# Attention in a sixteen-run tile order with rotary on GpSimd, five stage slots, raw gates: one change to an eight-core trunk-layer kernel

### Which function is being tuned?

```python
xm = rmsnorm(x) * (1 + scale1) + shift1
u, q, k, v, g_s, g_a = split(xm @ w_in)          # 1024 | 1024 | 256 | 256 | 2048 | 2048
y_ssm = ssm_branch(u)                            # bidirectional complex scan, GLU
q, k = rotary(q), rotary(k)                      # identity tables on context cores
o = attention(q * 128**-0.5, k, v, sink)         # 8 heads, window of 3 blocks + 256 cached keys + sink
merged = sigmoid(g_s) * (y_ssm @ w_ssm_o) + sigmoid(g_a) * (o @ w_attn_o)
x = x + gate1 * (merged @ w_out)
x = x + gate2 * conv_ffn(rmsnorm(x) * (1 + scale2) + shift2)
# outputs: final rmsnorm(x), context keys and values, final scan states
```

### Which lines change?

Four parts, in one step:

- *Mix.* Five stage tiles in place of three; the room comes from Ah and Bh (two tiles each in place of three, so their reuse waits for `y` of the round two before instead of three) and from `hfin`, which moves behind `um`. All stage tiles are copied with Identity; the gates are stored raw. The wait for the store of `hfin` moves from the end of mix to the end of SP's attention part.
- *Order in attention.* `by_tile` and `of_tokens`: within each block of 128 tokens the order is i, then j (eight runs of 16), where it was j, then i. vT, qT, kT and osrc are read or written with inner runs of 16 contiguous elements; the mask's rows and columns are permuted to match on the host.
- *Rotary on GpSimd.* Heads 1 to 7 are done by POOL (`pool_rope`: three tensor_tensor per head), ahead of its next weight loads. DVE keeps key heads 8 and 9 and head 0. The loads of z are issued after head 0's rotary sum.
- *Merge.* ACT takes the Sigmoid of the 96 gate tiles in place in `aux`, after the 24 GLU tiles; DVE's product waits for it.

```diff
-    NSG = 3
+    NSG = 5
...
-    hfin = tile("hfin_t", 2 * 64 * 5)
...
-    Ah = [tile("Ah%d" % i, GC * NJ, BF16) for i in range(3)]
-    Bh = [tile("Bh%d" % i, GC * NJ, BF16) for i in range(3)]
+    Ah = [tile("Ah%d" % i, GC * NJ, BF16) for i in range(2)]
+    Bh = [tile("Bh%d" % i, GC * NJ, BF16) for i in range(2)]
...
     um = [tile("um%d" % i, NTOK, BF16) for i in range(2)]
+    hfin_at = cur[0]
+    hfin = tile("hfin_t", 2 * 64 * 5)
@@ act_fills
             if is_v(nm, m):
-                to = vT3[:, m - 10, :].rearrange("p (j i) -> p i j", i=8)[:, t0 // NJ:(t0 + n_) // NJ, :]
-                e.activation(out=to, in_=ij(ps[:, :n_]), func=ACT.Identity).then_inc(*done("ev_act", ("vT", m, ti)))
-            e.activation(out=stage[i % NSG][:, :n_], in_=ps[:, :n_], func=ACT.Identity if nm == "wqk" else ACT.Sigmoid).then_inc(
+                to = by_tile(vT3[:, m - 10, :])[:, t0 // NJ:(t0 + n_) // NJ, :, :]
+                e.activation(out=to, in_=of_tokens(ij(ps[:, :n_])), func=ACT.Identity).then_inc(*done("ev_act", ("vT", m, ti)))
+            e.activation(out=stage[i % NSG][:, :n_], in_=ps[:, :n_], func=ACT.Identity).then_inc(
                 *done("ev_act", (nm, m, ti)))
@@ dve_scan (pe_y takes the same indices)
-        if r >= 3:
-            e.wait_ge(*at("ss_pe", ("y", rounds[r - 3][0], 2)))
-        e.tensor_tensor(out=Ah[r % 3], in0=Wd, in1=cosT, op=ALU.mult).then_inc(*done("ss_dve", ("Ah", r)))
-        e.tensor_tensor(out=Bh[r % 3], in0=Wd, in1=sinT, op=ALU.mult).then_inc(*done("ss_dve", ("Bh", r)))
+        if r >= 2:
+            e.wait_ge(*at("ss_pe", ("y", rounds[r - 2][0], 2)))
+        e.tensor_tensor(out=Ah[r % 2], in0=Wd, in1=cosT, op=ALU.mult).then_inc(*done("ss_dve", ("Ah", r)))
+        e.tensor_tensor(out=Bh[r % 2], in0=Wd, in1=sinT, op=ALU.mult).then_inc(*done("ss_dve", ("Bh", r)))
@@ sp_mix, its end
         e.wait_ge(*at("st_z", NG - 1))
-        e.wait_ge(*at("out_h", "all"))
...
+    def by_tile(t):
+        return t.rearrange("p (q i j) -> p i q j", i=8, j=16)
+
+    def of_tokens(t):
+        return t.rearrange("p i (q j) -> p i q j", j=16)
@@ sp_att
             if i >= 2:
-                e.wait_ge(*at("rope", (heads[i - 2], "sum")))
+                e.wait_ge(*at(rope_of(heads[i - 2]), (heads[i - 2], "sum")))
...
+        e.wait_ge(*at("out_h", "all"))
@@ pool_att
         e.dma_start(out=cv3, in_=din["cv"]).then_inc(*done("const_m", "all", by=16))
+        e.wait_ge(*at("rope", (0, "sum")))
         for k in range(8):
             e.dma_start(out=zsrc[:, k, :], in_=z_T[k * 128:(k + 1) * 128, :]).then_inc(*done("ld_z", "all", by=16))
...
+    def rope_of(h):
+        return "rope_p" if 1 <= h < 8 else "rope"
+
+    def pool_rope(e):
+        for h in range(1, 8):
+            i = heads.index(h)
+            P, Q = Pq[i % 2], Qq[i % 2]
+            e.wait_ge(*at("scaled", "s"))
+            e.wait_ge(*at("ld_p%d" % (i % 2), h))
+            e.tensor_tensor(out=P, in0=P, in1=ropeC, op=ALU.mult).then_inc(*done("rope_p", (h, "c")))
+            e.wait_ge(*at("ld_q%d" % (i % 2), h))
+            e.tensor_tensor(out=Q, in0=Q, in1=ropeS, op=ALU.mult).then_inc(*done("rope_p", (h, "s")))
+            e.wait_ge(*at("rope_p", (h, "s")))
+            e.tensor_tensor(out=by_tile(qT3[:, h, :]), in0=of_tokens(ij(P)), in1=of_tokens(ij(Q)), op=ALU.add).then_inc(
+                *done("rope_p", (h, "sum")))
@@ dve_rope_sum (key heads likewise)
-            to = qT3[:, h, :].rearrange("p (j i) -> p i j", i=8)
-            e.tensor_tensor(out=to, in0=P3, in1=Q3, op=ALU.add).then_inc(*done("rope", (h, "sum")))
+            e.tensor_tensor(out=by_tile(qT3[:, h, :]), in0=of_tokens(P3), in1=of_tokens(Q3), op=ALU.add).then_inc(*done("rope", (h, "sum")))
@@ pe_scores
         if qt == 0:
-            e.wait_ge(*at("rope", (h, "sum")))
+            e.wait_ge(*at(rope_of(h), (h, "sum")))
@@ dve_oT
-        to = ij(osrc[:, h, :])[:, :, qt * 16:(qt + 1) * 16].rearrange("p i j -> p j i")
-        e.tensor_copy(out=to, in_=out_oT(t).rearrange("p (j i) -> p j i", i=8)).then_inc(*done("at_dve", ("oT", t)))
+        to = ij(osrc[:, h, :])[:, :, qt * 16:(qt + 1) * 16]
+        e.tensor_copy(out=to, in_=out_oT(t).rearrange("p (i j) -> p i j", i=8)).then_inc(*done("at_dve", ("oT", t)))
@@ dve_att
                 dve_max(e, n)
-                if h < 7 and qt == 3:
-                    dve_rope_cos(e, h + 1)
-                if h < 7 and qt == 5:
-                    dve_rope_sin(e, h + 1)
-                if h < 7 and qt == 7:
-                    dve_rope_sum(e, h + 1)
@@ act_merge
+        for j, (nm, m, ti) in enumerate(mtiles):
+            n = TB[ti][1]
+            for i in (NG_ + 2 * j, NG_ + 2 * j + 1):
+                e.wait_ge(*at(aux_slot(i), i))
+                e.activation(out=aux[i % NST][:, :n], in_=aux[i % NST][:, :n], func=ACT.Sigmoid).then_inc(*done("gate", i))
@@ dve_merge
-                    e.wait_ge(*at(aux_slot(i + w), i + w))
+                    e.wait_ge(*at("gate", i + w))
@@ pool
         pool_att(e)
+        pool_rope(e)
         pool_weights(e, n_mix + NS, len(worder))
@@ kernel
+    nat = np.array([8 * (p % 16) + p // 16 for p in range(128)])
...
+        mask = np.ascontiguousarray(mask[nat].reshape(128, 8, 5, 128)[:, :, :, nat].reshape(128, 8, 640))
```

More of the change, by code:

```diff
@@ L345, in emit @@
     v3 = v_tm.rearrange("p (t c) -> p t c", c=256)
+    assert cur[0] <= hfin_at
     END = 229344
```

12 lines of the change are left out of this document (5 added, 7 removed).

### What did one profiled run look like?

The page is one execution under the profiler, slowest core; times in us unless marked ns, Lnnn a source line. Parts: engine busy times, 40 slices in busy tenths (PEclk is TensorE's granted clock), DMA queues, the critical chain, the costliest instruction groups (busy, mean ns, idle before and its releaser), DMA issues.

```text
span 2734.2 us, 39444 instructions; the slowest of 8 cores (2710.8 to 2734.2 us)
## 1 busy us (share of the span) xinstructions
PE 2223.4 (81%) x14354; PEld 1264.3 (46%) x14474; DVE 1525.5 (56%) x2337; ACT 705.7 (26%) x1183; POOL 95.9 (4%) x185
## 2 busy tenths in 40 slices
PE   0218988889989145479999699999999999999994
PEld 0114554555555133345555255555555555555552
DVE  3763687868877377755544745555555555111115
ACT  1214234434344144440011422222222222000000
POOL 0000000000000100000000000000000000000000
PEclk9758999989999567779999899999999999999997
DMA  9994687767877921037885233333333333633334
GB/s 166 222 226 96 136 172 176 180 149 174 181 166 163 212 59 39 20 100 203 215 232 167 60 62 62 62 62 62 62 62 62 62 62 74 167 62 57 63 64 164
DMA packets 112925, 327.17 MB, mean 120 GB/s; under 512 B 20960, under 2 KB 73568, under 8 KB 94944
## 3 DMA queue, kind: packets, MB, share of 16 engines
q0 software_dynamic: 26064, 169.95, 35.2%
q1 hardware_dynamic: 86672, 154.68, 18.0%
HBM read 427.54 MB, written 66.98 MB: 181 GB/s over the span
## 4 chain that ended last, share of the span: by engine, by line
PE 67%; DVE 15%; DMA 8%; issue 5%; ACT 2%; SPq 1%; another core or an unknown queue 1%; DVEq 1%; ACTq 0%
PE psum L1636 27%; PE psum L1719 14%; PE psum L710 8%; PE psum L1433 6%; DMA sg_T<-stage 4%; PE psum L1454 3%; PE psum L1458 3%; PE psum L766 2%; DVE qT L1228 2%; DVE osrc L1353 1%; DMA Qq<-qk_T 1%; DMA mmask_f<-mmask 1%; DMA kTo<-stage 1%; DVE x L1774 1%; PE psum L1318 1%
## 5 line engine op out<-in xcount | busy, mean ns | idle before, releaser
L1636 PE MATMUL psum<-xm,wbuf 128*128 128x512 bf16 (+1 forms) x4047 | 742.1, 343 | 9.1 <-DVE accA L1675 4.7
L1636 PEld LDWEIGHTS psum<-xm,wbuf 128*128 128x128 bf16 x4128 | 404.4, 98 | 347.0 <-issue 8.1
L710 PE MATMUL psum<-xm,wbuf 128*128 128x480 bf16 (+1 forms) x2112 | 423.2, 359 | 17.1 <-ACT stage L733 15.6
L1719 PE MATMUL psum<-act,wd 128*128 128x480 bf16 (+1 forms) x2112 | 380.9, 344 | 0.0
L710 PEld LDWEIGHTS psum<-xm,wbuf 128*128 128x128 bf16 x2112 | 210.2, 101 | 202.8 <-issue 48.7
L1719 PEld LDWEIGHTS psum<-act,wd 128*128 128x128 bf16 x2112 | 206.7, 98 | 174.0
L1524 DVE SCALAR_TENSOR_TENSOR x<-psum,modv,x 128x384 f32<-128x384 f32 (+1 forms) x192 | 75.5, 435 | 348.2 <-PE psum L1719 265.8
L733 ACT ACTIVATE stage<-psum 128x480 f32<-128x480 f32 x132 | 71.4, 541 | 280.6 <-PE psum L710 159.2
L1651 ACT ACTIVATE accB<-psum,convb_f,convw_f 128x1280 f32<-128x1280 f32 x44 | 62.3, 1417 | 310.6 <-PE psum L1636 310.6
L1433 PE MATMUL psum<-msrc,wbuf 128*128 128x480 bf16 (+1 forms) x768 | 138.6, 344 | 2.0 <-DVE msrc L1554 2.0
L1651 ACT ACTIVATE accA<-psum,convb_f,convw_f 128x1280 f32<-128x1280 f32 x44 | 62.4, 1417 | 265.9 <-PE psum L1636 263.9
(11 more groups left out here) (257 smaller groups left out, 2985.8 us busy)
## 6 DMA issues: line engine op xcount, KB each, us to landing
wbuf<-wmod POOLq DMA_DIRECT2D x48, 1024.0 KB, 13.3
wbuf<-wupa POOLq DMA_DIRECT2D x22, 1024.0 KB, 8.2
wbuf<-wupb POOLq DMA_DIRECT2D x22, 1024.0 KB, 8.1
wd<-wdown POOLq DMA_DIRECT2D x32, 704.0 KB, 6.3
sg_T<-stage SPq DMA_DIRECT2D x64, 240.0 KB, 5.0
aux<-sg_T SPq DMA_DIRECT2D x64, 240.0 KB, 3.8
x_t<-xT SPq DMA_DIRECT2D x4, 2560.0 KB, 68.5
x<-xT SPq DMA_DIRECT2D x16, 640.0 KB, 30.6
```

What stands on the lines that cost most here:

```text
L710: mm = e.matmul(ps[:, :n_], lhsT=wv[:, k, mi * 128:(mi + 1) * 128], rhs=xm3[:, k, t0:t0 + n_], start=(k == 0), stop=(k == 15))
L1636: mm = e.matmul(psum[:, base + t0:base + t0 + n], lhsT=wv[w][:, k, mi * 128:(mi + 1) * 128], rhs=xm2v[:, k, t0:t0 + n], start=(k == 0), st ...
L1719: mm = e.matmul(banks[ti][:, :n], lhsT=wv[:, k, :], rhs=act3[:, half * 22 + k, t0:t0 + n], start=(half == 0 and k == 0), stop=(half == 1 a ...
```

### How fast was the old version?

| | |
|---|---|
| median of 3 runs | 2734.85 us (2734.69 to 2758.21) |
| the profiled execution's own time | 2735.81 us |
| its span (slowest core, core 4) | 2734.2 us, so 1.6 us lie outside the span |
| spans of cores 0 to 7 | 2730.4, 2716.1, 2728.5, 2714.3, 2734.2, 2712.0, 2724.3, 2710.8 us |
| granted TensorE clock, cores 0 to 7 | 0.913 to 0.918 |
| PE, DVE, ACT, POOL busy, share of the span | 81%, 56%, 26%, 4% |
| chain that ended last, by engine | PE 67%, DVE 15%, DMA 8%, issue 5%, ACT 2% |

### Did it help?

Faster: a run takes 5.8% less time than it did.

The ratio of the changed kernel to the one before is 0.9421 (95% interval 0.9292 to 0.9551): faster. A later group of runs of the same kernel gave 0.9413 (0.9382 to 0.9444). The four runs of the first group have a median of 2644.12 us (2576.03 to 2879.85) against 2746.53 (2734.69 to 2820.7) beside them; the high ones of both kernels are runs in which the cores of one die had a lower granted clock, and the ratio leaves them out. The profiled execution took 2576.03 us, with a span of 2574.4 us (core 7) and, as before, 1.6 us outside it. The six runs of the changed kernel that the two ratios compare lie at 2576.0 to 2591.7. Forecast: 2614.

The account below looks back on a forecast made before the run. PE was taken to bound mix and merge, a PE-DVE-ACT loop attention; 39 + 0.5 + 14 + 55 + 12 = 120.5 us off 2735.8 gives 2615.3, 2614 at the runs' median. Range 2578 to 2676; forecast's own 2590 to 2640.

Parts of the forecast that it names:

- Mix (-39 forecast): Mix: five stage slots remove 34 us of PE holes, 5 given back to DVE waits, higher clock 10: -39 us.
- Rival A: Mix: DMA engines set the pace, five stores in flight land no faster than three; no gain, 2653 us; chance 0.12.
- A term I put at nothing: Mix: fewer ACT table loads and the dense vT write lie beside PE work, counted as 0 us.
- End of mix (-0.5): End of mix: the wait for hfin, 0.5 us behind the wait for z, goes: -0.5 us.
- Start of attention (-14): Before the first tile: rotary sums 4.3 us shorter for heads 8 and 0, head 0's load about 5 us: -14 us.
- Tiles, rotary off DVE (-55, 7.86 a head): Attention tiles: seven heads fall from 30.64 to 22.78 us without rotary on DVE, if POOL is in time: -55 us.
- Tiles, copy and clock (-1.5 a head, -12): Attention tiles: cheaper osrc copy, 0.70 to 0.35 us, and more tiles at clock 1.0: -1.5 us a head, -12 us.
- POOL beside the tiles (0): Attention tiles: POOL's rotary, 10 us a head, hides under 21.3 us heads, cost 0; each us above costs 7 us.
- Rival C: Attention tiles: POOL bounds seven heads, slower than before above 12.9 us an instruction; 2780 us at 15 us; chance 0.02.
- Rival B: Attention tiles: POOL and DVE share a way to SBUF, DVE stops 70 us, 2684 us; partly stopped 2650; chance 0.10.
- Merge (0): Merge: 96 Sigmoids, 50 us of ACT, fit beside PE's work; cost 0, at worst +6 us.
- Rival D: More gain than forecast: clock 1.0 through heads of 19.8 us (-12), mix at its end (-23); 2579 us; chance 0.10.

Follow-up runs that it names:

- The corners: Kernel before with one part only: new tile order (2674.94 us, tiles 184.2), or heads 1 to 7 rotary on GpSimd with z later (2676.85 us, tiles 178.3).
- The run with nine instructions: Changed kernel with nine GpSimd instructions a head in place of three, output not the reference's: span 2649.8 us, tiles 216.6 us.

### Why was the prediction right, and where it was not?

*Mix (-39 forecast).* Right by the medians, 41 us. But I had worked it out on core 4, and there it was too small: the window is 50 us shorter, and barrier 1 comes 55 us earlier (910.0 to 854.8), so that the agreement with the median is in part luck. By its terms on core 4: holes 70.9 to 39.2 is -31.7 where I had -34 + 5 = -29; PE's work with the clock is -18.3 where I took -10, half of the 19 that the clock alone would give: nearly all of it came. The store did not get cheaper to wait for by landing faster: its landing went from 5.0 to 6.0 us in the tables of DMA issues. Rival A, mix gains nothing, is out. The waits on DVE stayed about what they were, 28.3 us on this list against 26.5. The formula behind it (16.19 us over the slots against PE's 4.0 us a tile) said that four slots would do; four left 6 to 10 us.

*A term I put at nothing,* "Fewer table loads of ACT and the dense vT write lie beside PE work", is nothing with five slots (850.6 and 850.9), as forecast. With three slots raw gates are worth 12 to 20 us, so this holds only because the slots were there too. That what ACT does ahead of a scarce slot counts, and is hidden where none is scarce, is my reading of these four cases.

*End of mix (-0.5).* From the last window to barrier 1 core 4 had 22 us before and 17 after. The wait for `hfin` explains 0.5 of it; the rest was not tested.

*Start of attention (-14).* Right: -14.5. Its parts are near what I had, not equal: the load of head 0 -3.6 where I had -5, and the chain of core 4 has its first load at 18.44 in place of 20.23, which I had left unchanged. The corners give 7.4 us for the order alone (50.9 to 43.5; I had 8.6) and 5.3 for GpSimd with z behind (50.9 to 45.6; I had 5), 12.7 of 14.5.

*Tiles, rotary off DVE (-55, 7.86 a head).* Too small: with the old order on both sides it is 65.5, and 30.64 - 21.8 = 8.8 a head. I had taken head 7 of before, 22.78 us, as a head without rotary; but it ran behind the last halt, in part at clock 0.50. In the kernel with rotary on GpSimd and the order of before, such a head takes 21.8 us, so the row carried about 1 us of the rotary's price itself.

*Tiles, copy and clock (-1.5 a head, -12).* This is the step that failed. Measured are 31.4 to 31.7 us, 3.9 a head, above even the end that I gave (3.5). Two things were wrong in it. I took the copy at 0.35 us, like the scaling next to it (it is 0.21), with PE waiting for it only "in part of the tiles"; it counts in every tile, though an ordinary tile gains only 0.22 us before ACT sets its pace. That makes about 1.6 us of the 3.9, near my 1.5 for the copy and the clock together. And I looked at no other place: some 0.5 us a head lie in the short tiles and 1.8 at the head's start, where the strided copy also lengthened the sink's copy that PE waits for.

*POOL beside the tiles (0).* Right. 8.7 us a head against my 10; no PE wait for POOL. The run with nine instructions confirms the price beyond the cover, 7 us for each us a head, with the cover at 17.3 us in place of 21.3. Rival C would have needed over 12.9 us an instruction; the scattered sum, the dearest form seen here, takes 5.9. The Trainium skill (GPSIMD Engine Reference, section 3.1, Elementwise) gave an estimate of 2.8 us an instruction; the trace agrees, with 2.90.

*Rival B, a shared way to SBUF,* is out, by the 822 against 819 ns above. The Trainium skill (SBUF, State Buffer, section Who interferes with whom) says that a VectorE instruction with at most one input in SBUF does not exclude GpSimd, outside its two-port modes; DVE's maximum, scaling and copy read PSUM, and the traces agree. DVE instructions with two SBUF inputs beside POOL do not occur in the changed kernel's tiles, so their case stays untested.

*Merge (0).* Right: 358.8 and 358.75, with 51.9 us of Sigmoids on ACT:

```profile
L1533 ACT ACTIVATE aux<-aux 128x480 f32<-128x480 f32 (+1 forms) x96 | 51.9, 557 | 85.4 <-DMA aux<-sg_T 84.5
```

ACT waits for the gates' loads between them, and PE is busy 174.6 of 178 us, so ACT is not late for it.

*The sum.* Rival D (heads of 19.8 us, mix at its end, 2579) came nearest to the time, but by luck: heads were 17.3 us, at 0.93 over all the tiles, and mix did not reach its end of -62. The six compared runs, 2576.0 to 2591.7, lie at the lower edge of the range of 2578 to 2676, one of them 2 us below it, and all but one outside the forecast's own 2590 to 2640. Direction and places were right; one term, 12 us, was put at under 0.4 of the 31 that it measured, and mix on core 4 was 16 us short. The chances do not add up as written: by my own list the range leaves out half of B and all of C, 0.07 and not some 0.15.

### What carries over to other kernels?

In a loop between engines, an instruction's duration is not its price. Read the distance from turn to turn, once for each kind of turn (ordinary, short, first of a head): here 0.49 us of duration were 0.22 us in an ordinary tile, since the next record begins inside this one and another engine soon sets the pace, and about 0.9 a step where a head begins. A reference turn that ran right behind a halt is no clean reference. Two edits that act on the same instruction don't add up: take the one that removes it, and give the other only what is left (here 97 of 125 us). Once the big instructions are gone, look for the smallest that PE waits for: moving a one-column copy of 0.15 us ahead of work that itself waits gave 13 us.
